# Encoder layer with differential attention on eight cores: value weights issued first, mix norm factors spread by TensorE, ScalarE copies eight value tiles, small products between transposes

## Chip, cores and metric

The program runs on all 8 cores of one Trainium2 chip. Two cores share one of the four batch rows: each computes 2048 of its 4096 tokens, and both read all 4096 for keys and values. No core talks to another. The metric is the device time of the slowest core in microseconds (us).

## What is computed

One layer of an encoder. What matters here is its head:

```
h = rmsnorm(x, mix_norm_g)          # x: (4, 4096, 1024) float32
z = h @ w_in                        # 4096 columns: q k v gate_attn B C h_conv gate_conv, 512 each
o_A = differential attention of q, k, v, 4 heads, with ALiBi bias; o_A = o_A * silu(gate_attn)
o_B = B * conv3(C * h_conv) * silu(gate_conv)
x = x + concat(o_A, o_B) @ w_out
x = x + sigmoid(rmsnorm(x, ple_norm_g) @ w_g) * (p @ w_p)
return rmsnorm(x, final_norm_g)
```

rmsnorm(x, g) is x * rsqrt(mean(x*x) + eps) * g, so each token has one factor (rstd) and each of the 1024 columns one factor of mix_norm_g.

## The kernel before, in words

The order of all work is written out by a planner. `plan_projections` and `plan_attention` append steps (kind, key) to one list, and each of the five engines walks this list and issues the steps that are its own, in that order. A step ends with an increment of the semaphore of its kind; `done(kind, key)` is the count that another engine waits for. An engine works its steps strictly in the list's order: where one waits, all behind it on the same engine wait too.

Tokens come in tiles of 128. A tile k of x is 512 KB of float32. Its way through the first stage is:

- `load_x` (L1692): SyncE starts the load into one of 8 buffers. A second use of a buffer waits for the `xn` that read it.
- `sq` (L1450): ScalarE squares the tile and sums each row, once its load has landed.
- `eps`, `rstd` (L1576, L1581): GpSimd (POOL in the profile) makes the row's factor.
- `xn` (L1123): VectorE multiplies the tile by the row's factor and by GMIX, the 1024 column factors, and writes bfloat16.
- `x_p` (L906): TensorE transposes it in 8 pieces into a PSUM bank (`psT`). It waits for the `ht` of two tiles before.
- `ht` (L1129): VectorE copies that to HT, the transposed activations.
- `v` (L881, in `eight`): TensorE multiplies by the value weights, 8 products of 512 columns; `va` (L1139): VectorE copies the result to VA.

`turned(k)` in the plan stands for x_p, ht, the load of tile k+8 and, for later tiles, xn and the square of tiles further on. `values(k)` stands for v and va. After eight value tiles come the key products of tokens 0 to 1023 (`projected("k", h, j)`: 8 products, copied out by ScalarE at L1470 as `kq_out` and squared by GpSimd at L1606 as `kq_sq`), more value tiles, query products, and so on, with `turned` steps in between. Results go round through five PSUM banks (`turn_of`), and a product waits until the copy of the result five turns earlier is done. The first attention tile's scores are L993.

Weights lie in four buffers. Each is loaded by one DMA that GpSimd starts (L1541, `load_w`), which turns float32 into bfloat16: 2 MB are read and 1 MB is written. The value weights are issued once tile 0 of x has landed (L1571), the key weights after the plan's first two `turned` steps, the query weights after the first four key products.

GMIX comes from memory as 128 equal rows of 1024 float32, 512 KB, in the same SyncE queue as x, behind tile 0. The first `xn` waits for it. The identity for the transposes is made at the start by GpSimd (L1544 to L1555) and VectorE (L1107, L1110).

Of the kernel before, what the change touches and what calls it, by code (L numbers as in the profile page):

```python
# [17 lines left out]
NH = 4  # L18
# [84 lines left out]


EMPTIED = {"norm": "norm_max", "max_all": "neg_max", "v": "va", "kq": "kq_out", "gate": "gate_raw", "halo": "halo_raw", "c": "c_raw",
           "h": "u", "g": "g_raw", "b": "gb", "o_t": "mix_a", "y": "x1", "y_open": "x1_last", "y_last": "x1_last", "pg": "tanh_pg", "pp": "gated"}
# [7 lines left out]
class Plan:  # L114
# [26 lines left out]
    def turn_of(self, kind, key):  # L141
        if (kind, key) in self.bank:
            self.add(kind, key)
            return
        self.turn = (self.turn + 1) % len(self.ring)
        b = self.ring[self.turn]
        self.bank[kind, key] = b
        self.bank_free[kind, key] = self.emptied_by[b]
        self.emptied_by[b] = (EMPTIED[kind], key)
        self.add(kind, key)  # L150
# [45 lines left out]
def plan_projections(p):  # L196

    norms = []

    def tick():  # L200
        for n in list(norms):
            n[0] -= 1
            if n[0] <= 0:
                norms.remove(n)
                p.add("norm", n[1])
                p.add("norm_max", n[1])

    def projected(block, h, j):
        p.turn_of("kq", (block, h, j))
        tick()  # L210
        p.add("kq_out", (block, h, j))
        p.add("kq_sq", (block, h, j))
        if h == NH - 1:
            norms.append([2, (block, j)])

    def values(k):
        p.turn_of("v", k)
        tick()
        p.add("va", k)

    def squared(k):
        for kind in ("sq", "eps", "rstd"):
            p.add(kind, k)

    def turned(k):
        p.add("x_p", k)
        p.add("ht", k)
        if k + 8 < 20:
            p.add("load_x", k + 8)
        if k >= 2 and k + 2 < 16:  # L230
            p.add("xn", k + 2)
        if k >= 2 and k + 4 < 20:
            squared(k + 4)

    def tokens(n):
        for step in token_tile(p, n):
            if step[0] not in ("sq", "eps", "rstd") or step[1] >= 20:
                p.add(*step)

    p.add("load_x", 0)  # L240
    p.add("load_gmix", 0)
    p.add("load_w", "v")
    for k in range(1, 8):
        p.add("load_x", k)
    for k in range(2):
        squared(k)
        p.add("xn", k)
    for k in range(2, 4):
        squared(k)
    for k in range(2):  # L250
        turned(k)
        p.add("xn", k + 2)
        squared(k + 4)
    p.add("load_w", "k")
    for k in range(8):
        values(k)
        turned(k + 2)
        if k == 3:
            for kind in ("load_consts", "sel", "iotas"):
                p.add(kind, 0)  # L260
    for j in range(2):
        for h in range(NH):
            projected("k", h, j)
            if h == 2:
                turned(10 + j)
        if j == 0:
            p.add("load_w", "q")
    for kind in ("lam_mul", "lam_sum", "lam_exp", "t_diag", "t_unit", "fab", "bias0", "lam_sub", "lam"):
        p.add(kind, 0)
    for k in range(8, 12):  # L270
        values(k)
    for j in range(2):
        for h in range(NH):
            projected("q", h, j)
            if h == 2:
                turned(12 + j)
    for h in range(NH):
        projected("k", h, 2)
        if h % 2:
            turned(14 + h // 2)  # L280
    for h in range(NH):
# [335 lines left out]
def emptied_scores(i):  # L617
# [3 lines left out]
TRANSFERS = {"load_x", "load_w", "load_gmix", "load_consts", "load_wout", "load_pt", "load_wg", "load_gains", "load_x2", "x_t", "x1_t",  # L621
             "store", "half"}

# [34 lines left out]
class Memory:  # L658


    def __init__(self, nc, es):
        def din(name, shape):
            return nc.dram_tensor(name, shape, F32, kind="ExternalInput").ap()
# [9 lines left out]
        self.wp_d = din("w_p", [128, 2, D])  # L673
        self.gmix_d = din("gmix", [128, D])
        self.gfin_d = din("gfin", [128, D])
# [96 lines left out]
        self.JUNK = Carver(ZONE[:], zone_b, gth_at).take([128, D], BF16)  # L772
        mc = Carver(MIXCF[:], 4 * SO * 2)
        self.SQB = [mc.take([128, 512], BF16) for _ in range(8)]
        self.HTO = MIXCF[:, 2048:8192].rearrange("p (t c n) -> p t c n", t=6, c=8)
# [98 lines left out]
def tensor_program(pe, m, p, st, ld):  # L874
# [16 lines left out]
    for kind, key in p.steps:  # L891
# [5 lines left out]

        if kind == "x_p":
            k = key
# [5 lines left out]
            for c in range(8):  # L905
                ins = pe.transpose(out=m.psT[k % 2][:, c * 128:(c + 1) * 128], in_=m.XN[k % 2][:, c * 128:(c + 1) * 128],  # L906
                                   identity=m.ident_b[:])
            ins.then_inc(sem["x_p"], 1)

        elif kind == "v":  # L910
# [94 lines left out]
        elif kind == "pv":  # L1005
            t, e, g = TILES[key], key % NET, TILES[key]["group"]
            pe.wait_ge(*done("exp", key))
            if key == 0:
                pe.wait_ge(*done("va", 15))
            elif key == FIRST_OTHER:  # L1010
                pe.wait_ge(*done("va", 31))
# [92 lines left out]
def vector_program(dve, m, p, st, ld):  # L1104
# [8 lines left out]
    for kind, key in p.steps:  # L1113
        if kind == "xn":
            k = key
            dve.wait_ge(*done("rstd", k))
            if k == 0:
                dve.wait_ge(ld.gmix, 16)
            if k >= 18:
# [321 lines left out]
def scalar_program(act, m, p, st, ld):  # L1441
    done, sem = st.done, st.sem

    for kind, key in p.steps:
        if kind == "sq":
            k = key
            act.wait_ge(*ld.rows(k))
            if k:
# [88 lines left out]
def pool_program(pool, m, p, st, ld):  # L1537
    done, sem = st.done, st.sem

    def load_w(block):  # L1540
        pool.dma_start(out=m.WB[WBUF[block]].rearrange("p c n -> p (c n)"),  # L1541
                       in_=m.win_d[WBLOCK[block]]).then_inc(ld.w[WBUF[block]], 16)

    pool.memset(m.ident_f[:], 0.0).then_inc(sem["ident_0"], 1)  # L1544
    pool.wait_ge(*done("ident_0", 0))
# [11 lines left out]
    for kind, key in p.steps:  # L1557
        if kind == "load_w":
# [7 lines left out]
            elif key == "conv2":  # L1566
                pool.wait_ge(*done("b", (0, 3)))
            elif key == "conv3":
                pool.wait_ge(sem["gate"], 16)
            elif key == "v":  # L1570
                pool.wait_ge(*ld.rows(0))  # L1571
            load_w(key)

# [110 lines left out]
def sync_program(sp, m, p, st, ld):  # L1684
    done = st.done

    for kind, key in p.steps:
# [6 lines left out]
        elif kind == "load_gmix":  # L1694
            sp.dma_start(out=m.GMIX, in_=m.gmix_d).then_inc(ld.gmix, 16)

# [62 lines left out]
def _core_inputs(inputs, c):  # L1759
# [17 lines left out]
    def by_rows(w, n):  # L1777
# [8 lines left out]
        "w_p": by_rows(inputs["w_ple_proj"][0], 2),  # L1786
        "gmix": np.ascontiguousarray(np.broadcast_to(np.asarray(inputs["mix_norm_g"][0], dtype=np.float32)[None, :], (128, D))),
        "gfin": np.ascontiguousarray(np.broadcast_to(np.asarray(inputs["final_norm_g"], dtype=np.float32)[None, :], (128, D))),
# [20 lines left out]
```

## Time and profile before

| what | us |
|---|---|
| runs of the kernel before: median (lowest to highest of 3) | 843.16 (842.19 to 929.23) |
| the profiled execution, its own time | 838.9 |
| its span, core 5, the slowest (8 cores: 831.2 to 837.9) | 837.9 |
| TensorE busy in it | 763.1 (91%) |
| ScalarE, VectorE, GpSimd busy | 543.9, 412.0, 242.0 |

The highest of the three runs is one in which the chip as a whole was slower, and is left aside. The profile is that of one execution on one core. PE is TensorE's products, PEld its weight loads, DVE is VectorE, ACT ScalarE, POOL GpSimd, SP SyncE. An entry such as ZONE<-x names the written and the read memory; ZONE is one large scratch area that many buffers share.

### The profile page before, as it was taken

The page shows a single profiled execution, that of the slowest core. Times are in us where ns is not written, and L with a number is a line of the kernel's source. Part 1 is how long each engine was busy: PE and PEld are TensorE (multiplying, and loading weights), DVE is VectorE, ACT ScalarE, POOL GpSimd, SP SyncE. Part 2 cuts the span into 40 slices and gives each one's busy share as a digit, 9 for nine tenths or more (in the row PEclk, how much of TensorE's full clock was granted, in tenths as well). Part 3 has the DMA queues.
Part 4 walks back from the last instruction along what each step waited for, and adds up shares of the span by engine and source line. Part 5 has one row for each costly group of instructions (what it writes and reads, how often), then busy time and mean ns, then how long its engine had stood idle before and what let it go on. Part 6 is the DMA issues. An engine that isn't in the chain of part 4 may idle for free.

```text
span 837.9 us, 18280 instructions; the slowest of 8 cores (831.2 to 837.9 us)
## 1 busy us (share of the span) xinstructions
PE 763.1 (91%) x6344; PEld 420.6 (50%) x6344; DVE 412.0 (49%) x679; ACT 543.9 (65%) x677; POOL 242.0 (29%) x341
## 2 busy tenths in 40 slices
PE   0999999999899899999999999798989999999995
PEld 0544444565555455555554555454555545555442
DVE  3863344323325744455549657415343434344577
ACT  2444437866656667767655557687888878887443
POOL 2576632321100312330044451404040404031132
PEclk9999999999999999999999999999999999999998
DMA  8970245431340020022000243601331122240133
GB/s 210 272 204 1 54 116 142 105 66 27 66 87 1 2 52 2 1 102 52 1 2 1 52 65 62 152 15 26 58 107 52 27 64 68 98 127 14 39 76 150
DMA packets 46839, 58.98 MB, mean 70 GB/s; under 512 B 35488, under 2 KB 35616, under 8 KB 45472
## 3 DMA queue, kind: packets, MB, share of 16 engines
q1 hardware_dynamic: 43872, 43.66, 18.2%
q0 software_dynamic: 2880, 14.16, 9.8%
q8 instruction: 55, 0.90, 0.4%
q14 instruction: 32, 0.26, 0.1%
HBM read 55.19 MB, written 8.39 MB: 76 GB/s over the span
## 4 chain that ended last, share of the span: by engine, by line
PE 73%; DVE 8%; issue 7%; ACT 6%; DMA 3%; POOL 2%; DVEq 0%; ACTq 0%; SPq 0%; POOLq 0%
PE psR L881 23%; PE psA L1024 16%; PE psS L993 10%; PE psS L881 8%; PE psR L886 5%; PE psR L1089 4%; ACT ZONE L1501 4%; DVE ZONE L1258 2%; DMA WB<-w_in 2%; PE psR L1100 1%; DMA ZONE<-x 1%; PE psS L1089 1%; PE psS L989 1%; PE psA L906 1%; DVE ZONE L1382 1%
## 5 line engine op out<-in xcount | busy, mean ns | idle before, releaser
L1501 ACT ACTIVATE ZONE<-psS,bias 128x1024 bf16<-128x1024 f32 (+3 forms) x340 | 326.3, 1007 | 103.8 <-PE psS L993 88.6
L1024 PE MATMUL psA<-VA,ZONE 128*128 128x129 bf16 x3034 | 220.0, 222 | 8.2 <-DVE ZONE L1258 3.7
L1024 PEld LDWEIGHTS psA<-VA,ZONE 128*128 128x128 bf16 x3034 | 191.9, 98 | 66.6 <-issue 22.3
L993 PE MATMUL psS<-QT,KT 64*128 64x512 bf16 (+3 forms) x858 | 132.9, 359 | 14.8 <-ACT ZONE L1501 12.3
L881 PE MATMUL psR<-HT,WB 128*128 128x512 bf16 x536 | 127.1, 380 | 2.6 <-DVE SGA L1333 1.6
L881 PEld LDWEIGHTS psR<-HT,WB 128*128 128x128 bf16 x536 | 47.3, 98 | 73.6 <-issue 25.7
L1501 ACT ACTIVATE ZONE<-psS,bias_own 128x1024 bf16<-128x1024 f32 (+3 forms) x69 | 65.3, 1000 | 20.7 <-PE psS L993 14.8
L1612 POOL TENSOR_SCALAR c<-rs,neglam 128x4 f32<-128x4 f32 x15 | 6.9, 461 | 198.2 <-DVE rs L1286 198.1
L993 PEld LDWEIGHTS psS<-QT,KT 64*128 64x128 bf16 x858 | 34.3, 94 | 59.2 <-issue 36.6
L1674 POOL TENSOR_SCALAR v<-ss 128x1 f32<-128x1 f32 x32 | 8.6, 268 | 169.2 <-ACT QT L1509 69.5
L1606 POOL TENSOR_TENSOR MIXC<-KT 128x512 bf16<-128x512 bf16 x32 | 34.2, 1071 | 57.3 <-ACT KT L1470 56.4
L1089 PE MATMUL psR<-HT 128*128 128x512 bf16 x168 | 43.1, 380 | 1.8 <-DVE HT L1425 1.4
L1450 ACT ACTIVATE ZONE<-ZONE 128x1024 bf16<-128x1024 f32 x24 | 25.3, 1054 | 26.9 <-DMA ZONE<-x 26.8
L1425 DVE SCALAR_TENSOR_TENSOR HT<-HT,psR 128x512 f32<-128x512 f32 x20 | 13.7, 687 | 58.9 <-PE psR L1100 58.9
L1482 ACT ACTIVATE ZONE<-ZONE 128x512 f32<-128x512 f32 x32 | 20.2, 630 | 31.0 <-DVE ZONE L1232 31.0
L1123 DVE SCALAR_TENSOR_TENSOR ZONE<-ZONE,rstd_all 128x1024 bf16<-128x1024 f32 x24 | 32.4, 1355 | 13.6 <-POOL rstd_all L1581 11.6
L1232 DVE COPY ZONE<-psR 128x512 f32<-128x512 f32 x32 | 22.1, 689 | 20.8 <-PE psR L881 20.4
L881 PE MATMUL psR<-MIXC,WB 128*128 128x512 bf16 (+1 forms) x152 | 30.0, 349 | 1.9 <-DMA MIXC<-ZONE 1.4
L881 PE MATMUL psR<-HT,MIXC 128*128 128x512 bf16 x128 | 30.4, 380 | 0.0
L1398 DVE TENSOR_TENSOR KT<-psR,KT 128x512 f32<-128x512 f32 x12 | 8.3, 692 | 42.5 <-PE psR L886 42.5
L1139 DVE CAST VA<-psR 128x384 bf16<-128x384 f32 (+2 forms) x19 | 11.2, 591 | 35.2 <-PE psR L881 35.2
L886 PE MATMUL psR<-KT,SGA 128*128 128x512 bf16 x103 | 26.8, 380 | 1.7 <-issue 0.8
(214 smaller groups left out, 1058.0 us busy)
## 6 DMA issues: line engine op xcount, KB each, us to landing
ZONE<-x SPq DMA_DIRECT2D x24, 512.0 KB, 5.8
y<-HT SPq DMA_DIRECT2D x13, 512.0 KB, 2.6
WB<-w_in POOLq DMA_DIRECT2D x6, 1024.0 KB, 9.5
SGA<-x SPq DMA_DIRECT2D x8, 512.0 KB, 15.4
KT<-x SPq DMA_DIRECT2D x8, 512.0 KB, 3.6
VA<-x SPq DMA_DIRECT2D x8, 512.0 KB, 4.3
HT<-w_g POOLq DMA_DIRECT2D x1, 2048.0 KB, 14.9
y<-ZONE SPq DMA_DIRECT2D x3, 512.0 KB, 2.6
```

The source lines that it names most:

```text
L881: ins = pe.matmul(bank, lhsT=lhs(c), rhs=rhs(c), start=(c == 0), stop=(c == 7))
L886: return pe.matmul(bank, lhsT=lhs, rhs=m.WOUT[c][:, half * 512:(half + 1) * 512], start=start, stop=stop)
L993: ins = pe.matmul(m.psS[b][:, j * 512 + s0 * 128:j * 512 + s1 * 128], lhsT=m.KT[64 * j:64 * j + 64, h, kt * 128:(kt + 1) * 128], rhs=m.QT[ ...
L1024: ins = pe.matmul(m.psA[bk][:, col * 129:col * 129 + 129], lhsT=m.ET[e][:, j * 512 + sb * 128:j * 512 + (sb + 1) * 128], rhs=m.VA[:, t["h" ...
L1089: ins = pe.matmul(bank, lhsT=m.X1NT[turn_slot(t)][:, c, :], rhs=m.WG[:, c, cols], start=(c == 0), stop=(c == 7))
L1123: dve.scalar_tensor_tensor(out=m.XN[k % 2], in0=m.XT[row_slot(k)], scalar=m.rstd_all[:, k:k + 1], in1=m.GMIX, op0=ALU.mult, op1=ALU.mult). ...
L1232: dve.tensor_copy(out=m.GRAW[p.raw[kind, key]], in_=m.bank[p.bank[turn, key]]).then_inc(sem[kind], 1)
L1258: ins = dve.scalar_tensor_tensor(out=total[:, r, :], in0=src[:, r - r0, :], scalar=m.fAB[:, h, f0 + r:f0 + r + 1], in1=total[:, r, :], op0 ...
L1450: act.activation(out=m.JUNK, in_=m.XT[row_slot(k)], func=AF.Square, scale=1.0 / 32.0, accum_out=m.ss_all[:, k:k + 1]).then_inc(sem["sq"], 1)
L1482: act.activation(out=m.GTH, in_=m.GRAW[p.raw[raw, key]], func=AF.Tanh, scale=0.5).then_inc(sem[kind], 1)
L1501: act.activation(out=dst.rearrange("p (j q) -> p j q", j=2)[:, :, s0:s1], in_=scores, func=AF.Exp, bias=bias, scale=1.0).then_inc(sem["exp ...
L1606: pool.tensor_tensor(out=m.SQB[square_slot(block, h, j)], in0=dst, in1=dst, op=ALU.mult).then_inc(sem["kq_sq"], 1)
```

## The change

- GpSimd issues the value weights as its first instruction, without the wait for tile 0 of x.
- SyncE loads the column factors first, as [128, 8] float32, 4 KB in all. VectorE multiplies them with the identity to eight diagonal blocks (`g_diag`), TensorE multiplies a matrix of ones with that, two float32 products of 512 columns (`g_rows`), and VectorE copies the result into GMIX (`gmix`). The first xn waits for `gmix`.
- ScalarE does one tiny Square as soon as GpSimd's constants are there (`act_ready`), ahead of the first real one.
- After each of the first two transposed tiles TensorE multiplies the identity with itself 12 times (`warm`); nobody reads the result.
- The copies of value tiles 0 to 7 go from VectorE to ScalarE (`va_early`), behind the squares that the plan has put ahead of them.
- Squares and xn are planned by a new helper `rows`, which runs them ahead up to tile 8 in the value stage; transposes 8 and 9 move from the value stage to the key stage, and each key block of tokens 0 to 1023 now holds two transposes and two or three squares. The key weights are issued behind the factor of tile 3.

```diff
@@ Plan
+EARLY = 8
+WARM = 12
+LEAD = 9
...
-        self.emptied_by[b] = (EMPTIED[kind], key)
+        self.emptied_by[b] = ("va_early" if kind == "v" and key < EARLY else EMPTIED[kind], key)
@@ plan_projections
     def values(k):
         p.turn_of("v", k)
         tick()
-        p.add("va", k)
+        p.add("va_early" if k < EARLY else "va", k)
...
         p.add("ht", k)
         if k + 8 < 20:
             p.add("load_x", k + 8)
-        if k >= 2 and k + 2 < 16:
-            p.add("xn", k + 2)
-        if k >= 2 and k + 4 < 20:
-            squared(k + 4)
+
+    def rows(norms, squares):
+
+        while upto[0] < norms or upto[1] < squares:
+            if upto[1] < squares:
+                squared(upto[1])
+                if upto[1] == 3:
+                    p.add("load_w", "k")
+                upto[1] += 1
+            if upto[0] < min(norms, upto[1]):
+                p.add("xn", upto[0])
+                upto[0] += 1
+
+    upto = [0, 0]
...
-    p.add("load_x", 0)
     p.add("load_gmix", 0)
+    for k in range(8):
+        p.add("load_x", k)
     p.add("load_w", "v")
-    for k in range(1, 8):
-        p.add("load_x", k)
-    for k in range(2):
-        squared(k)
-        p.add("xn", k)
-    for k in range(2, 4):
-        squared(k)
+    for kind in ("act_ready", "g_diag", "g_rows", "gmix"):
+        p.add(kind, 0)
+    rows(1, 1)
+    rows(2, 4)
     for k in range(2):
         turned(k)
-        p.add("xn", k + 2)
-        squared(k + 4)
-    p.add("load_w", "k")
+        p.add("warm", k)
+        rows(k + 3, k + 5)
     for k in range(8):
         values(k)
-        turned(k + 2)
+        if k < 6:
+            turned(k + 2)
+            rows(min(k + 5, LEAD), min(k + 7, LEAD))
...
     for j in range(2):
         for h in range(NH):
             projected("k", h, j)
-            if h == 2:
-                turned(10 + j)
+            if h == 0 and j == 0:
+                rows(9, 10)
+            if h % 2:
+                k = 8 + 2 * j + h // 2
+                turned(k)
+                rows(k + 2, k + 3)
...
@@ tensor_program
+        if kind == "warm":
+            for _ in range(WARM):
+                pe.matmul(m.psM[:, 0:128], lhsT=m.ident_b[:], rhs=m.ident_b[:], start=True, stop=True)
...
+        elif kind == "g_rows":
+            pe.wait_ge(*done("g_diag", 0))
+            for n, b in enumerate((4, 7)):
+                ins = pe.matmul(m.bank[b], lhsT=m.ones_f, rhs=m.GMIX[:, n * 512:(n + 1) * 512], start=True, stop=True)
+            ins.then_inc(sem["g_rows"], 1)
@@ vector_program
+        if kind == "g_diag":
+            dve.wait_ge(ld.gmix, 16)
+            dve.tensor_tensor(out=m.GMIX.rearrange("p (a b) -> p a b", a=8), in0=m.ident_f[:].unsqueeze(1).to_broadcast([128, 8, 128]),
+                              in1=m.gcol.unsqueeze(2).to_broadcast([128, 8, 128]), op=ALU.mult).then_inc(sem["g_diag"], 1)
+
+        elif kind == "gmix":
+            dve.wait_ge(*done("g_rows", 0))
+            for n, b in enumerate((4, 7)):
+                ins = dve.tensor_copy(out=m.GMIX[:, n * 512:(n + 1) * 512], in_=m.bank[b])
+            ins.then_inc(sem["gmix"], 1)
...
             if k == 0:
-                dve.wait_ge(ld.gmix, 16)
+                dve.wait_ge(*done("gmix", 0))
@@ scalar_program
+        if kind == "act_ready":
+            act.wait_ge(*done("pool_consts", 0))
+            act.activation(out=m.JUNK[:, 0:1], in_=m.mhalf[:], func=AF.Square).then_inc(sem["act_ready"], 1)
+
+        elif kind == "va_early":
             k = key
+            act.wait_ge(*done("v", k))
+            act.activation(out=m.VA[:, :, k, 0:128], in_=m.bank[p.bank["v", k]].rearrange("p (h d) -> p h d", h=NH),
+                           func=AF.Copy).then_inc(sem["va_early"], 1)
@@ pool_program
+    load_w("v")
     pool.memset(m.ident_f[:], 0.0).then_inc(sem["ident_0"], 1)
...
-            elif key == "v":
-                pool.wait_ge(*ld.rows(0))
-            load_w(key)
+            if key != "v":
+                load_w(key)
@@ sync_program
-            sp.dma_start(out=m.GMIX, in_=m.gmix_d).then_inc(ld.gmix, 16)
+            sp.dma_start(out=m.gcol, in_=m.gmix_d).then_inc(ld.gmix, 16)
```

In the query and key products after that, `rows` calls of the same kind stand beside the `turned` steps of tiles 12 to 15, so that squares 15 to 19 are made there as before.

## Rows read from the trace of the kernel before

**Rows 1.** Stretches: length; PE, PEld, DVE, ACT, POOL busy; PEclk, DMA share, GB/s

```profile
0.00:20.93 20.93, 2.02 (x16) 1.57 (x17) 6.70 (x14) 5.88 (x9) 5.70 (x25) 1.00 0.88 210
...
28.16:41.20 13.04, 13.04 (x99) 7.36 (x97) 13.04 (x18) 4.99 (x9) 6.71 (x17) 1.00 0.96 238
41.20:107.56 66.36, 66.36 (x360) 30.33 (x358) 31.18 (x43) 27.86 (x53) 42.11 (x48) 1.00 0.36 96
...
113.30:838.00 724.70, 669.32 (x5820) 375.66 (x5820) 356.39 (x601) 497.71 (x594) 178.83 (x238) 0.99 0.24 57
```

**Rows 2.** Chain of waits that ended last, 0 to 130 us: start, length, what

```profile
6.34 14.35 DMA WB<-w_in
...
20.93 3.57 PE psR L881 x8
24.51 0.85 PE psA L906 x8
25.36 2.52 PE psS L881 x8
...
28.33 1.73 PE psS L881 x8
...
120.54 0.28 PE psS L993 x2
```

**Rows 3.** Waits of TensorE, 20 to 110 us: total, times, longest

```profile
PE psR L881 <- DMA WB<-w_in: 6.5, 1, 6.5
```

**Rows 4.** Timeline of the start: start, length, engine, line, what, idle before

```profile
1.06 0.20 POOL L1544 MEMSET ident_f<- 128x128 f32 x1 [0.38 <-POOLq L1743]
...
3.31 1.60 DVE L1110 TENSOR_SCALAR slope<-ident_f 64x64 f16<-64x64 f32 x8
...
5.80 1.28 ACT L1450 ACT_TABLE_LOAD   x1 [5.80 <-DMA ZONE<-x]
6.34 0.75 POOL L1541 DMA_DIRECT2D WB<-w_in  x1 [3.28 <-DMA ZONE<-x]
...
8.76 0.56 POOL L1581 TENSOR_TENSOR rstd_all<-v_all,mhalf 128x1 f32<-128x1 f32 x1
```

**Rows 5.** DMA issues: query weights (50 to 90 us), key weights (24 to 50), us to landing

```profile
ZONE<-w_in POOLq DMA_DIRECT2D x1, 1024.0 KB, 10.5
...
WB<-w_in POOLq DMA_DIRECT2D x1, 1024.0 KB, 13.6
```

**Rows 6.** Timeline of GpSimd and TensorE: issue of key and query weights, first query product

```profile
24.90 0.60 POOL L1541 DMA_DIRECT2D WB<-w_in  x1
...
51.20 0.64 POOL L1541 DMA_DIRECT2D ZONE<-w_in  x1
...
63.69 1.89 PE L881 MATMUL psR<-HT,ZONE 128*128 128x512 bf16 x8
```

**Rows 7.** Half a microsecond in which the query weights begin to move: TensorE, clock, DMA, GB/s

```profile
53.00:53.50 0.50, 0.50 (x4) 1.00 0.00 0
53.50:54.00 0.50, 0.50 (x4) 1.00 0.87 131
```

**Rows 8.** Timeline of ScalarE: squares of tiles 2, 3, 4 and 8 of x

```profile
11.38 1.06 ACT L1450 ACTIVATE ZONE<-ZONE 128x1024 bf16<-128x1024 f32 x1 [0.50 <-DMA ZONE<-x]
...
19.21 1.06 ACT L1450 ACTIVATE ZONE<-ZONE 128x1024 bf16<-128x1024 f32 x1 [6.68 <-DMA ZONE<-x]
...
21.48 1.06 ACT L1450 ACTIVATE ZONE<-SGA 128x1024 bf16<-128x1024 f32 x1 [1.12 <-DMA SGA<-x]
...
27.74 1.06 ACT L1450 ACTIVATE ZONE<-ZONE 128x1024 bf16<-128x1024 f32 x1 [0.55 <-DMA ZONE<-x]
```

**Rows 9.** Groups of instructions by shape: busy, mean ns of one, idle before

```profile
L1032 PE MATMUL psR<-ident_f,ZONE 128*128 128x128 f32 x60 | 10.1, 293 | 4.7 <-POOL ZONE L1652 3.1 <-DVE ZONE L1349 0.7 <-DVE ZONE L1232 0.6
...
L1349 DVE COPY ZONE<-psR 128x512 f32<-128x512 f32 x16 | 11.1, 691 | 24.2 <-PE psR L881 24.2
...
L1321 DVE TENSOR_TENSOR ZONE<-ZONE,rsd 128x512 f32<-128x512 f32 x1 | 0.7, 692 | 1.0 <-POOL rsd L1647 1.0
```

More of the change, by code:

```diff
@@ L271, in plan_projections @@
         values(k)
+        if k > 9:
+            rows(k + 4, k + 6)
     for j in range(2):
@@ L276, in plan_projections @@
                 turned(12 + j)
+                rows(min(15 + j, 16), 17 + j)
     for h in range(NH):
@@ L280, in plan_projections @@
             turned(14 + h // 2)
+            rows(16, 19 + h // 2)
     for h in range(NH):
@@ L621 @@
 TRANSFERS = {"load_x", "load_w", "load_gmix", "load_consts", "load_wout", "load_pt", "load_wg", "load_gains", "load_x2", "x_t", "x1_t",
-             "store", "half"}
+             "store", "half", "warm"}
 class Steps:
@@ L673, in __init__ @@
         self.wp_d = din("w_p", [128, 2, D])
-        self.gmix_d = din("gmix", [128, D])
+        self.gmix_d = din("gmix", [128, 8])
         self.gfin_d = din("gfin", [128, D])
@@ L773, in __init__ @@
         mc = Carver(MIXCF[:], 4 * SO * 2)
+        self.gcol = MIXCF[:, 0:16].bitcast(F32)
         self.SQB = [mc.take([128, 512], BF16) for _ in range(8)]
@@ L896, in tensor_program @@
                 pe.wait_ge(*done(*p.bank_free[turn]))
-        if kind == "x_p":
+        if kind == "warm":
+            for _ in range(WARM):
+                pe.matmul(m.psM[:, 0:128], lhsT=m.ident_b[:], rhs=m.ident_b[:], start=True, stop=True)
+        elif kind == "x_p":
             k = key
@@ L1008, in tensor_program @@
             if key == 0:
+                pe.wait_ge(*done("va_early", EARLY - 1))
                 pe.wait_ge(*done("va", 15))
@@ L1113, in vector_program @@
     for kind, key in p.steps:
-        if kind == "xn":
+        if kind == "g_diag":
[7 more added lines that the diff above has]
+            ins.then_inc(sem["gmix"], 1)
+        elif kind == "xn":
             k = key
@@ L1444, in scalar_program @@
     for kind, key in p.steps:
-        if kind == "sq":
+        if kind == "act_ready":
+            act.wait_ge(*done("pool_consts", 0))
+            act.activation(out=m.JUNK[:, 0:1], in_=m.mhalf[:], func=AF.Square).then_inc(sem["act_ready"], 1)
+        elif kind == "va_early":
             k = key
+            act.wait_ge(*done("v", k))
+            act.activation(out=m.VA[:, :, k, 0:128], in_=m.bank[p.bank["v", k]].rearrange("p (h d) -> p h d", h=NH),
+                           func=AF.Copy).then_inc(sem["va_early"], 1)
+        elif kind == "sq":
+            k = key
+            if k == 0:
+                act.wait_ge(*done("act_ready", 0))
             act.wait_ge(*ld.rows(k))
@@ L1786, in _core_inputs @@
         "w_p": by_rows(inputs["w_ple_proj"][0], 2),
-        "gmix": np.ascontiguousarray(np.broadcast_to(np.asarray(inputs["mix_norm_g"][0], dtype=np.float32)[None, :], (128, D))),
+        "gmix": np.ascontiguousarray(np.asarray(inputs["mix_norm_g"][0], dtype=np.float32).reshape(8, 128).T),
         "gfin": np.ascontiguousarray(np.broadcast_to(np.asarray(inputs["final_norm_g"], dtype=np.float32)[None, :], (128, D))),
```

## The prediction, made before the changed kernel ran

> **What bounds the kernel now.** I read the stages first, then the chain of waits through the first 130 us, then the waits of TensorE, and last the single instructions of the start. The profiled execution took 838.9 us; its span is 837.9, and 1.0 lies around it. By stages [rows 1] the 20.93 us before the first value product hold 2.02 us of TensorE work (16 transposes); from 28.16 to 107.56 TensorE is busy throughout (13.04 of 13.04 us, 66.36 of 66.36), and from 113.30 on for 669 of 724.7. The chain [rows 2] says the same in order: the value weights are issued at 6.34 and land at 20.69, and from there it is TensorE piece after piece. The only wait that TensorE has between 20 and 110 us is the 6.5 us on the value weights [rows 3]; tile 0 of x has then long landed, at 5.8 [rows 4]. All that the change touches therefore counts by one number: how much earlier TensorE stands at the same point of this gapless run. I take the start of value tile 2 (28.33 in the chain). What is won there arrives at the end, if nothing later in the run becomes late; loads after 100 us follow from TensorE's and VectorE's own steps and move along.
>
> **Before value tile 2 there are two losses**: the wait up to 20.93, and the half-speed clock. The 8 products of tile 0 take 3.57 us (446 ns each), tile 2's follow each other in 1.73 / 8 = 216 ns [rows 2]. So this stretch runs at the lower level, 1.2 GHz, though the granted clock reads 1.00 in the windows; TensorE had done 16 transposes in 20.9 us before. It reaches 2.4 GHz during tile 1 (2.52 us), having worked without a pause since 20.93. From 20.93 to 28.33 it needs 7.4 us; at the upper level the same is 2 x 1.73 + 2 x 0.45 = 4.36. At most 3.0 us of clock are to be had.
>
> **The change, part by part.**
>
> *Value weights first.* POOL issues them at about 1.06, where its first memset stands now [rows 4]. Two rows bound the landing: 10.5 us for the query weights, which share only the end of an x backlog, and 14.35 for the value weights now, amid x [rows 2, 5]. So they land between 11.6 and 15.4; x is being loaded all through, so I take 15.4. POOL's memsets, and with them the identity, slip by the 0.75 us of the issue [rows 4].
>
> *What x pays for it.* A square starts as soon as its tile is there. Square 2 starts at 11.38, square 3 at 19.21, square 4 at 21.48, and square 8 at 27.74, one per 1.57 us by then [rows 8]. So while the value weights moved, from about 11.4 to 20.7, only x3 and some 0.4 of x4 came in. That is 1.4 tiles in 9.3 us. With the weights first this slow stretch lies at the start. The query weights' bytes begin to move at 53.5, 2.3 us after their issue [rows 6, 7], so I let the slow stretch go from 3.4 to 12.7: x0 lands at about 9.5 (5.8 now) and x1 at about 13, x2 at 14.6, x3 at 16.1. A second sum bears x1 out: the value weights (2.1 MB read) and two tiles (1.05 MB) at about 300 GB/s, which is the x tiles and weights of the first 26 us by their bytes, need 10.5 us after 2.5. The dropped 512 KB gmix load is in that sum. The bounds for x1: 7.7, if x is not slowed (x0 as now and 1.57 more, with a little for the queue), and 15.4, if only one tile passes beside the weights.
>
> The Trainium skill (DMA: Bandwidth & Descriptors, the section on queues, rings and completion order) says that a DMA engine takes turns between the queues that have work, one packet at a time. By that rule the tiles at the head of their own queue are late by what the weights take, and rival A below is out. The trace agrees as far as x3 goes, which came 7.8 us after x2 beside the weights where tiles alone follow at 1.57 [rows 8].
>
> *Norm factors.* gmix becomes a 4 KB load, a VectorE product, two f32 products of 512 columns, and two copies. VectorE's own start (to 4.9 now [rows 4]) slips to 5.7. The product is twice the 0.69 us of a 512-column product with a broadcast operand [rows 9]: to 7.1. For the f32 products no row exists. Below stand two cold bf16 products, 0.9 us; from above, the f32 transposes take 10.1 us for 60, 168 ns each [rows 9], where 8 bf16 ones of the same width took 0.85 us cold and 0.45 warm, 56 each, a ratio of 3, so 3 x 446 ns x 2 = 2.7, and twice that as the far end, 5.4. I take 2.7, the row of the same type: to 9.9. Two copies of 0.69 [rows 9]: 11.3, between 9.5 and 14. From x0's landing to its factor it is now 5.8 to 9.32 with a table load of 1.28 in it [rows 4]; the early activation takes that load out, so 2.3 us: 11.8. The norm factors are thus just hidden behind x0; each us over 11.8 would shift the start.
>
> *The start of TensorE.* xn of tile 0 11.8 to 13.1, its transposes (0.85 cold [rows 2], and a step's delay) to 14.1, then 12 small products. Cold transposes of the same width follow each other in 0.85 / 8 = 106 ns, so 1.3 us: 15.4. xn of tile 1: 13 + 2.4 = 15.4 to 16.7; transposes to 17.8; again 1.3: tile 0's value product starts at 19.1 (20.93 now). Here the small products lie on the path, 1.3 of the 19.1, and the weights (15.4) don't. The clock decides the rest: all warm, tile 2 starts at 19.1 + 4.36 = 23.5; as cold as now, at 26.5. TensorE will have worked from 13.1 on with one pause of 1.4 us, where before tile 0 it now stands idle for 6.5. I take the upper level from early in tile 0: 24.0, a gain of **4.3 us**. xn 2 (x2 at 14.6, behind ht 0) ends at 18.7 and isn't late.
>
> *ScalarE's copies of eight value tiles.* VectorE is busy for all of 28.16 to 41.20 too [rows 1], with 18 instructions, three a tile, so it runs level with TensorE's 1.73 + 0.45 a tile or just behind; the five banks and the two transposes ahead cover it, since TensorE has no gap. So the copies are worth 0. If VectorE were what sets the pace, the copies' 0.69 us a tile would be worth at most 8 x 0.69 = 5.5, but TensorE could not use it. ScalarE is idle for 8 of the 13 us [rows 1]. The copies stand behind squares 5 to 8, which wait for x; five banks give them four tiles of 2.18 us.
>
> *Later order.* The key weights are issued at about 19 instead of 24.90 [rows 6]. They took 13.6 [rows 5], so 32.6, and they are wanted at 41.2 - 4.3 = 36.9: 4 us to spare. Transposes 8 and 9 go into the key stage, the same work. Squares and factors move, each in the shadow of TensorE.
>
> **The sum**: 838.9 - 4.3 = 834.6 for a profiled execution. The median of the runs shown is 843.16, 4.3 above the profiled one, so the same step down gives a median of about 839.
>
> **The rivals.**
> A, *x is not slowed.* If x0 and x1 came as now, the factors (11.3) set the start and xn 1 ends at 13.9: two rounds of transposes (0.85) and small products (1.3) behind xn 0 (12.6) end at about 17.2, tile 2 starts at 21.6, gain 6.7: 836.5. For it: square 2 starts at 11.38, 5 us after the weights were issued [rows 8]. Against it: the weights' bytes may not have moved by then, and x3 came late.
> B, *the start brings little*: x1 at 15.4, or a cold clock. v0 at 21.5 and warm, or 19.1 and cold, put tile 2 at 25.9 to 26.5: gain about 2, so 841.2.
> C, *slower: the query weights take the place of the value weights.* They are issued behind the last key square of the first block, at 51.20, land 10.5 later at 61.7, and are wanted at 63.69 [rows 5, 6]: only 2.0 to spare. POOL runs in order, and the new plan puts factors 9 to 11, which wait for x, before that issue. Wanted at 63.69 - 4.3 = 59.4 with the 13.6 us of a contended load, an issue at 50.1 eats the whole gain, and each us beyond it is a loss. I expect the issue at 46.9 plus up to 1.5. At 52 the kernel ends at 845.
>
> **How the numbers follow.** My forecast 0.55, A 0.17, B 0.2, C 0.08. Forecast: 839.0. A and B span 836.5 to 841.2, and the executions of one kernel differ by some 4 us (838.9 profiled, 843.16 median), so 833.5 to 843.5. No case reaches 2% (16.9 us), about what a measurement of this kernel can tell from no change: faster 0.02, within 0.97, slower 0.01.
>
> **What would show it.** The first value product at about 19 with the value weights landed several us earlier; square 0 starting near 9.5 and square 1 near 13 (A: 6 and 8); value products at 216 ns from early in tile 0 (B: 446); tile 2's start near 24; no wait for the query weights (C: one of over 2 us near 59); the chain's first score product at 116.2 instead of 120.54 [rows 2]. The prediction is wrong if TensorE has gaps between tile 2 and the scores, or if a late stage gives the gain back.

## The result, and the profile of the changed kernel

The changed kernel takes 841.43 us (median of 20 runs, 839.66 to 878.38), the kernel before 843.63 on the same chip (20 runs, lowest 841.19). The ratio is 0.9967, 95% interval 0.9955 to 0.9979: 2.8 us faster, between 1.8 and 3.8, and so well within 2% of the kernel before. The forecast was 839.0 with a gain of 4.3. In some executions the cores of a die run at a lower clock, and the ratios here leave those out.

The profiled execution of the changed kernel took 840.12 us, that of the kernel before 838.9. So the two profiles, one execution each, disagree in sign with 20 against 20 runs; the 838.9 lies under the lowest of all 20 timed runs of its kernel. It is an ordinary time for that kernel on the chips of the experiments below (medians 838.6 to 838.8), so the profile of the kernel before may come from another chip than the 20 runs; nothing here shows which. I therefore read *where* things happen from the profiles, and *how much* they are worth from the ratios and the mean spans of many runs.

The timeline of the start, slowest core (start, length, engine, line, what, idle before):

```profile
1.06 0.40 SPq L1750 DMA_DIRECT2D MIXC<-gmix  x1
...
1.55 0.75 POOL L1596 DMA_DIRECT2D WB<-w_in  x1 [0.88 <-POOLq L1798]
...
7.58 2.05 PE L938 MATMUL psS<-ZONE,VA 128*128 128x512 f32 x2 [7.58 <-DVE ZONE L1148]
7.61 1.06 ACT L1505 ACTIVATE ZONE<-ZONE 128x1024 bf16<-128x1024 f32 x1 [1.70 <-DMA ZONE<-x]
...
9.42 1.92 PE L938 MATMUL psA<-ZONE,VA 128*128 128x512 f32 x2
...
12.05 0.68 DVE L1154 COPY ZONE<-psA 128x512 f32<-128x512 f32 x1
12.83 1.28 DVE L1166 SCALAR_TENSOR_TENSOR ZONE<-ZONE,rstd_all 128x1024 bf16<-128x1024 f32 x1
...
14.26 1.01 PE L931 MATMUL psA<-ident_b,ZONE 128*128 128x128 bf16 x8 [2.93 <-DVE ZONE L1166]
...
15.07 1.48 PE L921 MATMUL psA<-ident_b 128*128 128x128 bf16 x12
15.99 1.06 ACT L1505 ACTIVATE ZONE<-ZONE 128x1024 bf16<-128x1024 f32 x1 [7.23 <-DMA ZONE<-x]
...
18.29 1.28 DVE L1166 SCALAR_TENSOR_TENSOR ZONE<-ZONE,rstd_all 128x1024 bf16<-128x1024 f32 x1 [4.17 <-POOL rstd_all L1636]
...
20.52 1.49 PE L921 MATMUL psA<-ident_b 128*128 128x128 bf16 x12
...
21.80 2.77 PE L902 MATMUL psR<-WB,HT 128*128 128x512 bf16 x8
...
22.13 0.61 POOL L1596 DMA_DIRECT2D WB<-w_in  x1
```

Look at the two squares of ScalarE (L1505). Square 0 starts at 7.61, square 1 only at 15.99, after 7.23 us of idle that ended with the landing of x. Before, square 2 had started by 11.38 [rows 8]. Behind square 1 hangs everything: the factor, xn of tile 1 (18.29), its transposes, 12 small products, and the first value product at 21.80.

The chain of waits says the same, and then goes on into the gapless run (it answers to [rows 2]):

```profile
1.98 13.87 DMA ZONE<-x
15.99 1.16 ACT ZONE L1505 x2
17.63 0.56 POOL rstd_all L1636
18.29 1.30 DVE ZONE L1166
19.72 1.01 PE psA L931 x8
20.73 1.28 PE psA L921 x12
22.01 2.57 PE psR L902 x8
...
25.02 1.73 PE psS L902 x8
26.75 0.45 PE psA L931 x8
27.19 1.73 PE psS L902 x8
...
31.19 0.53 PE psA L931 x8
31.72 2.10 PE psS L902 x8
```

The first link is no longer the value weights (landed at 20.69 before) but x tile 1, landed at 15.85. The waits of TensorE from 10 to 130 us (total, times, longest; [rows 3] before):

```profile
PE psA L931 <- DVE ZONE L1166: 6.1, 2, 3.2
...
PE psR L902 <- DMA ZONE<-w_in: 0.2, 1, 0.2
```

The 6.5 us wait on the value weights is gone. In its place are 6.1 us of waits on xn of tiles 0 and 1, and 0.2 on the query weights. The weights' issues, from issue to landing, up to 21.9 us (answers to [rows 5]):

```profile
ZONE<-x SPq DMA_DIRECT2D x7, 512.0 KB, 15.7
...
WB<-w_in POOLq DMA_DIRECT2D x1, 1024.0 KB, 14.1
MIXC<-gmix SPq DMA_DIRECT2D x1, 4.0 KB, 2.2
```

The value weights land 14.1 us after their issue, at 15.65, and x tile 1 at 15.85: they come together. Being issued first has hardly shortened their load (14.35 before [rows 2]).

The clock. Core 5 shows it best. Its TensorE in the timeline:

```profile
14.27 0.61 PE L931 MATMUL psA<-ident_b,ZONE 128*128 128x128 bf16 x8 [2.93 <-DVE ZONE L1166]
14.71 0.83 PE L921 MATMUL psA<-ident_b 128*128 128x128 bf16 x12
19.77 1.01 PE L931 MATMUL psA<-ident_b,ZONE 128*128 128x128 bf16 x8 [4.22 <-DVE ZONE L1166]
20.57 1.48 PE L921 MATMUL psA<-ident_b 128*128 128x128 bf16 x12
21.85 3.62 PE L902 MATMUL psR<-WB,HT 128*128 128x512 bf16 x8
```

The same core in three stretches (columns as in [rows 1]):

```profile
14.00:15.50 1.50, 1.23 (x20) 1.13 (x20) 0.12 (x1) 0.00 (x0) 0.00 (x0) 0.99 1.00 330
15.50:19.70 4.20, 0.05 (x1) 0.00 (x0) 1.37 (x2) 3.45 (x6) 1.82 (x3) 0.50 0.99 323
19.70:24.00 4.30, 4.24 (x26) 2.87 (x27) 3.67 (x4) 2.30 (x4) 3.72 (x6) 0.50 1.04 351
```

The granted clock is the last column but two. After the f32 products this core was at the upper level (2.4 GHz: 0.83 us for 12 small products). Then TensorE stood idle for 4.2 us behind xn of tile 1, the granted clock read 0.50 (1.2 GHz), the next 12 small products took 1.48 and the value products 3.62, as cold as before [rows 2].

### The profile page after: what moved, and what is told of

It reads as the page before. It is cut to its first block, busy times and chain, and to the rows that moved or that the text cites. A ratio compares the mean times of both kernels' runs of the same rounds, so it can differ in the third digit from the quotient of the medians.

```text
span 839.1 us, 18345 instructions; the slowest of 8 cores (832.2 to 839.1 us)
## 1 busy us (share of the span) xinstructions
PE 772.8 (92%) x6372; PEld 424.6 (51%) x6372; DVE 411.0 (49%) x674; ACT 548.6 (65%) x686; POOL 243.1 (29%) x341
## 4 chain that ended last, share of the span: by engine, by line
PE 73%; DVE 9%; issue 7%; ACT 6%; DMA 3%; POOL 1%; DVEq 0%; SPq 0%; ACTq 0%; POOLq 0%
PE psR L902 22%; PE psA L1056 16%; PE psS L1024 10%; PE psS L902 8%; PE psR L907 5%; ACT ZONE L1556 4%; PE psR L1121 4%; DMA ZONE<-x 2%; DVE ZONE L1301 2%; PE psR L1132 1%; PE psS L1121 1%; PE psS L1020 1%; PE psA L931 1%; DVE ZONE L1425 1%; DMA MIXC<-ZONE 1%
## 5 line engine op out<-in xcount | busy, mean ns | idle before, releaser
L1556 ACT ACTIVATE ZONE<-psS,bias_own 128x1024 bf16<-128x1024 f32 (+3 forms) x69 | 65.4, 999 | 20.4 <-PE psS L1024 15.2
L1537 ACT ACTIVATE ZONE<-ZONE 128x512 f32<-128x512 f32 x32 | 20.2, 630 | 32.2 <-DVE ZONE L1275 32.2
L1166 DVE SCALAR_TENSOR_TENSOR ZONE<-ZONE,rstd_all 128x1024 bf16<-128x1024 f32 x24 | 34.6, 1446 | 6.7 <-POOL rstd_all L1636 4.5
L1505 ACT ACTIVATE ZONE<-ZONE 128x1024 bf16<-128x1024 f32 x24 | 25.3, 1053 | 18.9 <-DMA ZONE<-x 18.6
L1275 DVE COPY ZONE<-psR 128x512 f32<-128x512 f32 x32 | 22.1, 690 | 21.4 <-PE psR L902 21.1
L1631 POOL TENSOR_SCALAR v_all<-ss_all 128x1 f32<-128x1 f32 x32 | 13.9, 436 | 44.9 <-ACT ZONE L1505 43.6
## 6 DMA issues: line engine op xcount, KB each, us to landing
SGA<-x SPq DMA_DIRECT2D x8, 512.0 KB, 15.6
```

Source lines behind the costliest of these rows:

```text
L1166: dve.scalar_tensor_tensor(out=m.XN[k % 2], in0=m.XT[row_slot(k)], scalar=m.rstd_all[:, k:k + 1], in1=m.GMIX, op0=ALU.mult, op1=ALU.mult). ...
L1275: dve.tensor_copy(out=m.GRAW[p.raw[kind, key]], in_=m.bank[p.bank[turn, key]]).then_inc(sem[kind], 1)
L1505: act.activation(out=m.JUNK, in_=m.XT[row_slot(k)], func=AF.Square, scale=1.0 / 32.0, accum_out=m.ss_all[:, k:k + 1]).then_inc(sem["sq"], 1)
L1537: act.activation(out=m.GTH, in_=m.GRAW[p.raw[raw, key]], func=AF.Tanh, scale=0.5).then_inc(sem[kind], 1)
L1556: act.activation(out=dst.rearrange("p (j q) -> p j q", j=2)[:, :, s0:s1], in_=scores, func=AF.Exp, bias=bias, scale=1.0).then_inc(sem["exp ...
```

## The experiments

Experiments 1 to 8 ran on one chip and 9 to 12 on another, each beside the kernel before, whose median is 838.6 to 838.8 us on both. The 843.6 of the first measurement isn't met again, so I take that for yet another chip, the first of three. With each stands its ratio to the kernel before, with the 95% interval, and where it helps the mean span of the eight cores, which scatters less (kernel before 834.3 to 834.7). "v0" is the first value product, over the eight cores.

**1. The kernel before, again.** No edit.

> The kernel before itself, against itself, for the spread and for a second profile of it. Theory 1 (the profiled execution of before, 838.9 us, was an unusually good one: 843.6 is the median of 20): the ratio is 1.000 within 0.3%, and a second profile has a span near 842 with a lower granted clock or a later first score product than 119.05. Rival (the profiled executions are typical and the start of the changed kernel really is no earlier): the second profile looks as the first, span near 838, first score product near 119.

Ratio 0.9986 [0.9969, 1.0003]. The profiled execution took 837.46, v0 at 20.2 to 21.4. The same program differs from itself by 0.14% here, so effects under about 1.5 us can't be told with one ratio. The kernel runs 5 us faster here than in the first measurement, so the expectation of a span near 842 wasn't met: the second profile looks like the first, as the rival had it.

**2. Weights first alone.**

```diff
+    load_w("v")
...
-            elif key == "v":
-                pool.wait_ge(*ld.rows(0))
-            load_w(key)
+            if key != "v":
+                load_w(key)
```

> The kernel before with one edit: the value weights issued as GpSimd's first instruction. The 512 KB of column factors and the old plan stay. Theory 1 (the weights land at about 15.6, but tile 1 of x only then too, because both are carried by the same engines, and the factors' 512 KB come on top): weights at 15.5 to 16, x0 near 7, square 1 at 17 or later, first value product between 20 and 22, so not over 1 us from before: ratio 0.998 to 1.002. Rival (the order of issue is the gain): first value product at 16 to 18, ratio 0.996 or less.

Ratio 0.9989 [0.9971, 1.0007], v0 at 20.6 to 22.2, square 1 at 16.1 to 17.7. The wait on the weights turns into one on x1 and nothing is won (mean span 0.4 us less, within its noise): the order of two transfers on shared engines was changed, not their sum. Tile 0 of x lands as early as before, at 4.7 to 6.3.

**3. Changed, without the small products.**

```diff
-        p.add("warm", k)
```

> The changed kernel without the 24 small products. Theory 1 (they stand on the way to the first value product, 1.3 us behind the transposes of tile 1, and what they give back is a sooner fast clock): first value product 1.3 us earlier, at about 20.5, its 8 products cold at 3.5 us instead of 2.2 to 3.6, tile 2 within 0.5 us of the changed kernel's; ratio to before 0.996 to 0.998. Rival (they carry the gain): tile 2 starts over 1.5 us later and the ratio is 0.999 or more.

Ratio 0.9961 [0.9946, 0.9977]. v0 moved to 20.1 to 20.9, 1.2 us earlier in the mean of the cores; its eight products took 3.5 to 3.6 us on six cores and 2.9 on two. Tile 2 starts at 26.6 in the mean, where the changed kernel has 27.2 and 27.5 (experiment 5), so the small products cost more than they give back.

**4. Changed, value tile 0 ahead of the transposes of tile 1.**

```diff
+    turned(0)
+    p.add("warm", 0)
...
-    for k in range(2):
-        turned(k)
-        p.add("warm", k)
-        rows(k + 3, k + 5)
-    for k in range(8):
+    values(0)
+    turned(1)
+    rows(3, 5)
+    turned(2)
+    rows(5, 7)
+    for k in range(1, 8):
```

> The changed kernel with the value product of tile 0 planned ahead of the transposes of tile 1 (the copy of tile 0 ahead of xn of tile 1 on VectorE, the small products only behind tile 0's transposes). Theory 1 (the weights land at 15.6 and tile 0 then only waits for its place in the order behind tile 1, which lands at 15.9): tile 0's value product at 15.9 to 16.5, tile 1's near 22 (24.9 now), tile 2's near 24.5 (27.2 to 28.3 now), and the kernel 2 to 3 us faster than the changed one: ratio to before 0.993 to 0.995. Rival (tile 2 waits for x2 and what follows is bound by x anyway): tile 2 no earlier than 26.5, ratio 0.996 to 0.998 as the changed kernel.

Ratio 0.9970 [0.9955, 0.9985]. TensorE's timeline (core 5, the slowest):

```profile
16.22 2.96 PE L905 MATMUL psR<-WB,HT 128*128 128x512 bf16 x8 [0.31 <-DMA WB<-w_in]
...
20.04 0.61 PE L934 MATMUL psA<-ident_b,ZONE 128*128 128x128 bf16 x8 [0.86 <-DVE ZONE L1169]
...
22.88 1.01 PE L934 MATMUL psA<-ident_b,ZONE 128*128 128x128 bf16 x8 [2.24 <-DVE ZONE L1169]
...
23.69 3.62 PE L905 MATMUL psS<-WB,HT 128*128 128x512 bf16 x8
```

v0 comes at 15.8 to 16.4 on all cores, as expected, nearly 6 us earlier. But tile 2 starts at 25.9 to 28.0, not at the 24.5 I had expected: the transposes of tiles 1 and 2 each wait for their xn, and tile 1's products, again cold (3.62), stand behind both. On three of the eight cores tile 1's products are at the upper level (1.89 us), and there tile 2 still starts at 25.9 to 26.0.

**5. The changed kernel again, on the second chip.** No edit.

> The changed kernel itself, beside the kernel before and three variants of it on one chip. Both theories: ratio to before 0.996 to 0.998, first value product near 22, square 1 near 16. If the 0.81 granted clock between 30 and 40 us on one die belongs to the change (theory 1, more dense work at once), it shows in this profile too; if it belongs to the chip or the execution (rival), it does not.

Ratio 0.9977 [0.9964, 0.9991], which is 1.9 us; by the mean spans, 833.2 against 834.5, it is 1.3. Both are less than the 2.8 of the first chip, with overlapping intervals, and the kernel before against itself gave 0.9986 (experiment 1). No core's granted clock falls to 0.81 between 30 and 42 us.

**6. Changed, but the value weights wait for x0 again.**

```diff
-    load_w("v")
...
-            if key != "v":
-                load_w(key)
+            elif key == "v":
+                pool.wait_ge(*ld.rows(0))
+            load_w(key)
```

> The changed kernel with the value weights issued where they were before, once x0 has landed. Theory 1 (what the weights win x1 loses, so their place is worth nothing; the gain comes from the 512 KB less and the later part): weights land at 19 to 20.5, x1 at 9, first value product at 19.3 to 20.8, cold at 3.5 us or faster thanks to the products before it; ratio within 0.15% of the changed kernel's. Rival (the early issue carries the gain): ratio 0.9985 or more, 0.2% worse than the changed kernel.

Ratio 1.0016 [1.0002, 1.0029], mean span 835.9. Against experiment 5 that is 0.39%, or 2.7 us by the medians and by the mean spans. The timeline of its slowest core:

```profile
10.19 1.06 ACT L1505 ACTIVATE ZONE<-ZONE 128x1024 bf16<-128x1024 f32 x1 [0.78 <-DMA ZONE<-x]
11.71 1.06 ACT L1505 ACTIVATE ZONE<-ZONE 128x1024 bf16<-128x1024 f32 x1 [0.37 <-DMA ZONE<-x]
...
14.76 0.60 POOL L1596 DMA_DIRECT2D WB<-w_in  x1
...
21.64 2.29 PE L902 MATMUL psR<-WB,HT 128*128 128x512 bf16 x5 [4.95 <-DMA WB<-w_in]
...
25.85 1.06 ACT L1505 ACTIVATE ZONE<-SGA 128x1024 bf16<-128x1024 f32 x1 [6.90 <-DMA SGA<-x]
```

My first theory (the place of the value weights is worth nothing) falls here: the early issue matters, as the rival says. What TensorE waits for is the value weights, 5.0 us on this core. They are issued once x0 has landed, at 6.7 to 9.2 over the cores (5.4 to 6.7 before), and the load is as long as ever (14.67 us here), so v0 comes at 21.6 to 23.6. Behind the long wait the products are slow for longer (tile 1's take 2.6 to 2.7 us on five cores, 1.89 on all in experiment 5), and tile 2 starts at 29.2 in the mean, 1.8 us after that of experiment 5. The key weights are now issued at 14.76, on top of the value weights, since the new plan ties them to x3, and ScalarE waits 6.9 us for x tile 5. But that wait isn't on TensorE's way: from the landing of the weights on it works without a gap over 0.3 us up to 42.9 on this core. So "first" is worth nothing in the kernel before (experiment 2) and some 3 us in the changed one, which has another plan and another load of the factors.

That x0 lands late is a side effect of the change. With the 4 KB load of the column factors ahead of it (the changed kernel, 5, 6, 9) x0 lands at 6.1 to 8.7, with x0 first (the kernel before, 1, 2) at 4.7 to 6.3, whether or not the value weights go first; 0.45 us of that is x0's later issue (1.51 against 1.06). Between 2 and 6 us a core moves 150 to 164 GB/s in the mean of the eight with the small load ahead, and 250 to 262 without it (the kernel before, 1, 2, 11). By an estimate from these rates that is 0.4 MB not moved, of the 0.5 MB that the change saves. No run has the 4 KB load behind x0, so whether its place or its shape does it stays open.

**7. Changed, value copies on VectorE.**

```diff
-EARLY = 8
+EARLY = 0
...
-                pe.wait_ge(*done("va_early", EARLY - 1))
```

> The changed kernel with the eight value copies back on VectorE. Theory 1 (they are covered by the banks, worth 0): ratio within 0.1% of the changed kernel's. Rival (VectorE sets the pace of the value stage: 2.39 us a tile against TensorE's 2.18): the key products start up to 1.5 us later, ratio 0.1 to 0.2% worse.

Ratio 0.9982 [0.9965, 0.9999], mean span 833.5 against 833.2 of experiment 5. The copies are worth nothing that can be measured.

**8. Experiment 4 without small products.**

```diff
     turned(0)
-    p.add("warm", 0)
     rows(2, 4)
     values(0)
```

> The changed kernel with the value product of tile 0 ahead of tile 1's transposes and without any small product. Theory 1 (two waits removed, both on the way to tile 1): first value product at 15.9, cold at 3.5, tile 2 near 25.5; ratio 0.994 to 0.996. Rival (without small products the clock is slow longer and eats it): tile 2 at 26.5 or later, ratio 0.996 to 0.998.

Ratio 0.9976 [0.9963, 0.9989]; v0 at 15.9 to 16.4, tile 2 at 25.9 to 27.8. The early v0 brings nothing over experiment 3, whose tile 2 starts at 25.9 to 27.3.

**9. The kernel before, with the weights first and the factors spread by TensorE** (the old plan; no small products, copies on VectorE).

```diff
+    for kind in ("act_ready", "g_diag", "g_rows", "gmix"):
+        p.add(kind, 0)
...
-        self.gmix_d = din("gmix", [128, D])
+        self.gmix_d = din("gmix", [128, 8])
...
+    load_w("v")
```

> The kernel before with the value weights first and the spread factors with the early ScalarE activation, but with the old plan: no small products, copies on VectorE, squares and transposes where they were. Weights first alone gave 0.9989. Theory 1 (in the first 20 us every byte ahead of x1 and the weights costs time, so the 508 KB less are worth 1.0 to 1.5 us; the new plan is worth nothing by itself): square 1 at 15.5 to 16.2 (16.1 to 17.7 with weights first alone), first value product 19.5 to 20.5, ratio 0.996 to 0.998, as the changed kernel. Rival (the new plan carries the gain): ratio 0.9985 to 1.000.

Ratio 0.9979 [0.9967, 0.9991], mean span 832.2 against 834.3, 2.2 us less (experiments 3 and 4: 2.0 less). v0 at 19.9 to 21.0, tile 2 at 25.2 to 27.2. These two parts, with the early activation, bring at least as much as the whole change does; the new plan of squares and norms adds nothing that can be measured. Against experiment 2 the factors are worth another 0.1% by the ratios, at the resolution. By the mean spans it is clear of it: 0.4 us less than the kernel before there (give or take 0.5, two standard errors), 2.2 here (give or take 0.4). Square 1 starts at 16.0 in the mean, against 16.8.

**10. Changed, no small products, value tiles 0 and 1 both ahead** of the transposes of tile 2.

```diff
+    turned(0)
...
+    values(0)
+    turned(1)
+    rows(3, 5)
+    values(1)
+    turned(2)
+    rows(4, 6)
+    turned(3)
+    rows(6, 8)
+    for k in range(2, 8):
```

> The changed kernel without small products, with the value products of tile 0 ahead of the transposes of tile 1 and those of tile 1 ahead of the transposes of tile 2. Theory 1 (after the first product TensorE waits for xn 2 before it may do tile 1): tile 1 at 21.5 instead of 23, tile 2 near 25 to 25.5 instead of 25.9 to 27.8, key products 0.5 to 1 us earlier than 39.2; ratio 0.995 to 0.997. Rival (the clock is slow through tile 1 either way, or the wait only moves to tile 2): tile 2 at 26 or later, ratio 0.997 to 0.998.

Ratio 0.9998 [0.9985, 1.0011]: the gain is gone. The timeline of core 2, the slowest:

```profile
16.06 3.57 PE L907 MATMUL psR<-WB,HT 128*128 128x512 bf16 x8 [1.18 <-DMA WB<-w_in]
...
21.82 3.57 PE L907 MATMUL psS<-WB,HT 128*128 128x512 bf16 x8 [0.94 <-DVE HT L1177]
...
25.19 0.72 PE L936 MATMUL psA<-ident_b,ZONE 128*128 128x128 bf16 x8
...
26.01 0.69 DVE L1177 COPY HT<-psA 128x1024 bf16<-128x1024 bf16 x1 [3.14 <-PE psA L936]
26.62 1.28 DVE L1171 SCALAR_TENSOR_TENSOR ZONE<-ZONE,rstd_all 128x1024 bf16<-128x1024 f32 x1
...
28.15 0.61 PE L936 MATMUL psA<-ident_b,ZONE 128*128 128x128 bf16 x8 [2.24 <-DVE ZONE L1171]
```

v0 and v1 start as early as meant (15.8 to 16.3, 21.2 to 21.8). But the transposes of tile 2 now stand behind the cold products of tile 1 on TensorE (25.19). VectorE works in order too: its copy of these transposes comes at 26.01 and xn of tile 3 only behind it, at 26.62, though the factor of tile 3 was ready by 21.4, when the key weights, which stand behind it, were issued (21.39). The transposes of tile 3 wait 2.24 us for that xn, and tile 2's products, cold once more, start at 28.59. The wait was moved and not removed, as the rival says, and on this core each pause is followed by products at the lower level.

**11. Changed, with the 512 KB of spread factors loaded behind x0** instead of made by TensorE.

```diff
-    for kind in ("act_ready", "g_diag", "g_rows", "gmix"):
-        p.add(kind, 0)
+    p.add("act_ready", 0)
...
-        self.gmix_d = din("gmix", [128, 8])
+        self.gmix_d = din("gmix", [128, D])
```

> The changed kernel with the column factors loaded as 512 KB again, behind x0, and no spreading on TensorE. Theory 1 (bytes count at the start): square 1 at 16.5 to 17.5 instead of 15.5 to 16.4, first value product at 22.5 to 23.5, ratio 0.1 to 0.2% worse than the changed kernel, 0.998 to 1.000. Rival (the two f32 products, the copies and the factors' wait cost as much as the bytes): ratio as the changed kernel, 0.997 to 0.998.

Ratio 0.9998 [0.9982, 1.0015], square 1 at 16.1 to 17.4 (0.8 us later in the mean than in experiment 5), v0 at 21.9 to 23.2 (also 0.8 later). The bytes come back as lateness of x1 and take most of the gain with them. Against experiment 5, which ran on another chip, that is 0.2%, about the resolution; the mean span is 0.5 us less than the kernel before, against 1.3.

**12. Experiment 3 again.**

> The changed kernel without the small products once more, beside other runs of the kernel before: 0.9961 stood against 0.9977 for the changed kernel in another call. Theory 1 (small products sit on the way and give nothing back): ratio 0.995 to 0.997 again. Rival (that was the spread of such comparisons): ratio 0.997 to 0.9985.

Ratio 0.9973 [0.9960, 0.9987]. With experiment 3 the mean is 0.9967; with the small products, over the first result and experiment 5, it is 0.9972. They bring nothing. Whether they cost up to half a microsecond of the whole time isn't settled, and no version beat the changed kernel beyond the noise.

## Why the prediction was right in sign and range, and too large

**The step that failed** is "What x pays for it". I let the slow stretch, in which 1.4 tiles of x come beside the weights, run from 3.4 to 12.7 and had x1 at about 13, within 7.7 and 15.4. It landed at 15.85, beyond even my far bound; square 1 started between 15.3 and 16.5 on all cores. The two halves of the step didn't fit each other: before, the slow stretch ended with the landing of the weights, and I had the weights land at 15.4, but ended the stretch at 12.7. In the run it lasts as long as the weights' load (1.6 to 15.65), and what landed on this core in that time was x0, with x1 right behind. The dropped 512 KB, which I had in the sum, had their effect (experiments 9 and 11). But the sum went by 300 GB/s: the weights (2.1 MB read) and two tiles (1.05 MB) took from 2.5 to 15.85, which is 236, and part of that is the slow start behind the 4 KB load (experiment 6). The Trainium skill (DMA: Bandwidth & Descriptors, the section on queues, rings and completion order) has a DMA engine take turns packet by packet between the queues with work. The trace fits that: x1 and the weights landed 0.2 us apart, and giving the weights the first turn only exchanged who waits (experiment 2).

**What followed from it.** v0 came at 21.80 instead of 19.1. The chain behind x1 was as I had written it: x1 plus 2.4 for the factor, 1.3 for xn, a step of 1.1, then 1.3 of small products; 15.9 + 6.1 gives 22.0. This is rival B, "x1 at 15.4", by mechanism: v0 at 21.5, tile 2 at 25.9 to 26.5 (measured 27.19) and 841.2 for the kernel, where 841.43 was measured. Rival B had a chance of 0.2 and the forecast 0.55, and B should have had more.

**The clock.** "The upper level from early in tile 0" rested on a pause of 1.4 us; it was 2.5 to 4.2. The eight products of tile 0 took 2.77 us on the slowest core and 3.62 on core 5, where 1.73 was forecast for most of them. From v0 to tile 2 the cores need 5.5 us in the mean, 6.5 before: 1.0 was had of the at most 3.0. The second round of small products paid that back: without them v0 is 1.2 to 1.4 us earlier and mostly cold, and tile 2 0.6 to 0.8 us earlier (experiments 3, 12).

**Terms that held, and misses without effect.** The weights landed at 15.65 (15.4), and the copies measured 0 (experiment 7). Missed were these: x0's square began at 7.61, not at 9.5. The two f32 products took 3.8 us (2.7, within 0.9 to 5.4), and the factors were ready at 12.73, not 11.3. x0's factor was there at 9.83, so they were not "just hidden" behind x0: they set the start of tile 0, and only the late x1 hid that. The key weights were issued at 22.13, not 19, because their factor waits for x3.

**Rival C was at work, in small.** The query weights were issued at 52.03, not at 46.9 to 48.4, and took 12.2 us instead of 10.5. On three cores of the changed kernel TensorE waits for them, up to 0.6 us, and in every other run with the new plan on four to seven cores, up to 1.9 and 0.9 in the mean without small products (experiment 3). In the runs with the old plan (the kernel before, 1, 2, 9) no core waits for them. Experiments 9 and 12 start tile 2 at the same time and differ in this. So the new plan takes back part of what an earlier start wins.

**Size.** The gain was added up at the start of value tile 2, and there the profiles show next to none. The 27.19 of the slowest core now and the 28.33 before are of two different cores. The mean over the eight cores says more:

| profile | v0 | tile 2 | first score product | mean span less than the kernel before, over all runs |
|---|---|---|---|---|
| before; experiment 1 | 20.9; 20.7 | 27.4; 27.3 | 118.9; 119.2 | 0; 0.3 |
| 2, weights first | 21.3 | 27.4 | 119.5 | 0.4 |
| 9, and factors | 20.6 | 26.5 | 118.0 | 2.2 |
| changed; experiment 5 | 21.8; 21.7 | 27.2; 27.5 | 120.0; 118.9 | (first chip); 1.3 |
| 3; 12, no small products | 20.6; 20.4 | 26.6; 26.5 | 119.1; 118.0 | 2.0; 1.7 |
| 11, factors from memory | 22.5 | 28.0 | 120.4 | 0.5 |
| 6, late weights | 22.6 | 29.2 | 121.1 | -1.4 |

The versions whose tile 2 is earliest win most, so the start counts, as I had said. But the changed kernel's tile 2 stands where it stood before, and its first score product is no earlier (the chain's, for which 116.2 was forecast, is at 121.43 against 120.54). On the first chip the lower clock between 30 and 40 us, below, costs the slowest core about 1.5 us on the way. The ratios nevertheless win 2.8 and 1.9 us. So experiments 2, 9 and 11 explain the sign, but more than 1 us of the size is not explained, and single executions differ by 1 to 2 us. That the result lies in the range is in part luck: 833.5 to 843.5 reaches to 0.1 us below the kernel before's own median of 843.63.

What is shown is that x1 sets the start, that the early issue alone brings nothing and brings 2 us together with the dropped bytes, and that copies and small products don't pay; where the gain arises to the microsecond is not.

## What to carry to other kernels

Two transfers that share the DMA engines took their sum here, whichever was issued first: before moving one ahead, ask what the first dependent step of the *other* needs, and look for bytes to drop. Count the second consumer too: here the weights and x0 were in time, and x1 decided. Look also at what a tiny load does at the head of a queue; with this one of 4 KB ahead, the first tile landed 1.5 us later in the mean. Small products for the clock did not pay here, where pauses of 2.5 to 4.2 us followed the first round and the second round lay between a transpose and the first real product; no run shows what they do where they fill the pause. And a reordering that starts one step 6 us earlier gains only if the steps behind it on in-order engines are early as well. Compare the same core, or the mean of all, between two profiles: the slowest core changes.

## What the runs showed of the hardware that was not expected

An f32 product with 512 columns (recorded as two instructions; the two products are entries of 2.05 and 1.92 us) takes some 1.9 us, 4.3 times the 446 ns of a cold bf16 one, where the f32 transposes had suggested 3 times. And on the first chip the granted clock of one die fell to 0.81 from about 30 to 40 us while TensorE was fully busy:

```profile
32.00:34.00 2.00, 2.00 (x13) 1.01 (x12) 1.71 (x2) 0.09 (x1) 2.00 (x3) 0.81 1.03 193
```

Eight products took 2.10 us there instead of 1.73. From tile 2 to the second key product the chain needs 17.1 us, where the same pieces at 1.73 and 0.45 make 15.6: some 1.5 us. The other die doesn't show it, nor does any core of the kernel before, nor any core of the changed kernel on the second chip (1.00 for 30 to 42 us). Whether the change makes it likelier on that chip is left open.
